# One of 32 experts kept outside the weight ring, the lora tile loaded earlier, and two norms computed in one pass

**Trace summary.** The page is one execution under the profiler, slowest core; times in us unless marked ns, Lnnn a source line. Parts: engine busy times, 40 slices in busy tenths (PEclk is TensorE's granted clock), DMA queues, the critical chain, the costliest instruction groups (busy, mean ns, idle before and its releaser), DMA issues. The chain is left out here.

```text
span 1448.8 us, 17188 instructions
## 1 busy us (share of the span) xinstructions
PE 1173.2 (81%) x7198; PEld 755.9 (52%) x7198; DVE 427.1 (29%) x917; ACT 231.1 (16%) x421; POOL 41.9 (3%) x45
## 2 busy tenths in 40 slices
PE   5999675678878777878783599999779949998895
PEld 2786565222222222222222387689778837576874
DVE  1347424210110001010102623865550240246122
ACT  2041212000000000000001210423111110026121
POOL 0000000100000000000001100000000000000000
PEclk9999786799999999999996799999889969999897
DMA  9946814499999999999995044310013313332110
GB/s 368 330 152 216 312 58 166 194 420 428 426 427 426 428 428 427 427 427 427 426 386 178 33 147 143 116 59 3 3 45 106 126 58 116 116 117 87 55 62 29
DMA packets 75706, 322.44 MB, mean 223 GB/s; under 512 B 9216, under 2 KB 10240, under 8 KB 63104
## 3 DMA queue, kind: packets, MB, share of 16 engines
q1 hardware_dynamic: 72512, 311.10, 54.3%
q0 software_dynamic: 3136, 10.49, 1.9%
HBM read 309.25 MB, written 12.32 MB: 222 GB/s over the span
## 5 line engine op out<-in xcount | busy, mean ns | idle before, releaser
L454 PE MATMUL bank<-work,ring 128*128 128x256 f32 x1536 | 346.8, 387 | 21.6 <-DVE work L1871 5.8
L454 PEld LDWEIGHTS bank<-work,ring 128*128 128x128 f32 x1536 | 296.4, 194 | 71.2 <-issue 12.7
L643 PE MATMUL bank<-ring,work 128*64 128x512 f32 x1024 | 251.3, 643 | 38.7 <-DMA ring<-in_w_up 25.2
L643 PEld LDWEIGHTS bank<-ring,work 128*64 128x64 f32 x1024 | 77.7, 141 | 190.4 <-issue 168.4
L657 PE MATMUL bank<-ring,work 128*64 128x512 f32 x512 | 116.9, 598 | 16.5 <-DVE work L1614 16.5
L1611 DVE TENSOR_TENSOR work<-bank,work 128x256 f32<-128x256 f32 x32 | 13.6, 425 | 316.1 <-ACT work L1118 316.1
L657 PEld LDWEIGHTS bank<-ring,work 128*64 128x64 f32 x512 | 33.9, 136 | 78.9 <-issue 54.8
L273 DVE RECIPROCAL rst<-root 128x256 f32<-128x256 f32 (+1 forms) x12 | 22.6, 1886 | 131.2 <-ACTq L284 131.2
L454 PE MATMUL bank<-xt,ring 128*128 128x256 f32 x256 | 56.3, 380 | 2.7 <-DVE xt L1836 2.2
L1618 DVE COPY work<-bank 128x512 f32<-128x512 f32 x32 | 22.1, 692 | 121.6 <-PE bank L657 121.6
L729 PE MATMUL bank<-ring,work 128*128 128x512 f32 x128 | 55.8, 594 | 0.8 <-issue 0.8
(11 more groups left out here) (392 smaller groups left out, 1161.8 us busy)
## 6 DMA issues: line engine op xcount, KB each, us to landing
ring<-in_w_gate SPq DMA_DIRECT2D x32, 2048.0 KB, 17.7
ring<-in_w_up SPq DMA_DIRECT2D x32, 2048.0 KB, 22.1
ring<-in_w_down SPq DMA_DIRECT2D x32, 2048.0 KB, 22.6
ring<-in_ada_w SPq DMA_DIRECT2D x12, 2048.0 KB, 12.2
ring<-in_a_w_in SPq DMA_DIRECT2D x8, 2048.0 KB, 8.0
ring<-in_w_in SPq DMA_DIRECT2D x5, 2048.0 KB, 17.1
yrow_scratch<-work SPq DMA_DIRECT2D x64, 128.0 KB, 21.7
ring<-in_ple_gate SPq DMA_DIRECT2D x4, 2048.0 KB, 7.9
```

Source lines behind the costliest of these rows:

```text
L454: last = pe.matmul(bank[:, j * T:(j + 1) * T], w[:, c, fs[i + j] * P:(fs[i + j] + 1) * P], rhs[:, c, :], start=(c == 0), stop=(c == nc_ - 1))
L643: last = pe.matmul(psum[2 + p_][64 * half:64 * half + 64, :], x_c, gate_up[:, c, half], start=(c == 0), stop=(c == DC - 1))
```

**Old kernel.**

| | before |
|---|---|
| time, median of 3 | 1453.52 us (1451.19 to 1457.12) |
| profiled execution: time / span | 1450.96 us / 1448.8 us |
| TensorE busy (matmul) | 1173.2 us, 81% |
| VectorE / ScalarE / GpSimd busy | 427.1 / 231.1 / 41.9 us |
| mean granted TensorE clock | 0.92 |
| DMA moved | 322.44 MB, mean 223 GB/s |
| expert loop (first gate matmul to last down matmul) | about 266 to 766 us of the span |

**Task.**

```python
def first_block(...):
    ...
        y = hierarchical_moe(h, ...)          # per expert: (silu(x @ w_gate[e]) * (x @ w_up[e])) @ w_down[e]
        x = x + g_f * y
    return rms_norm(x, final_norm_g)          # first norm

def second_block(x, ...):
    h = x
    for i in range(DEPTH_2):
        xn = rms_norm_2(h, norm_pre[i])       # second norm, directly on the first one's result
        if i < N_A:
            y = rwkv7_time_mix(xn, ...)       # xmix = xn + (x_prev - xn) * mu; lora and r, k, v, g projections
        ...
        h = h + rms_norm_2(y, norm_post[i])   # h, the output of the first norm, is used again here
```

**Change tried.**

- Expert 16's three matrices get places of their own in the work buffer. They are loaded right behind expert 1's, before the loop starts, and expert 16 is still taken seventeenth. The ring carries the other 31; from expert 17 on the two halves of the ring change their parity. The buffers `yg` and `comb` share the place of expert 16's gate and up; the zeroes for the spare rows come from `xet[1]` instead of `yg`.
- The first tile of the second block, `lora`, is loaded ahead of the last expert's row store; all other tiles still wait until the rows have been gathered.
- The final norm and the next norm are computed in one pass. The squares of x and of x times the final gain go through TensorE together; the second norm's variance is the second sum times the square of the first norm's reciprocal root; `xn` is formed directly from x with the product of both gains. The scaling of `xt` by the final norm is done later, behind the fourth blend.

```diff
-        RMS_PARTS = [2, 1, 1, 1] + [2] * 8
+        RMS_PARTS = [2, 1, 1, 1, 2, 3, 0] + [2] * 5
...
-                    ("yg", 4096), ("comb", 2048),
...
+        RESIDENT = 16
+        resident = work[:, work_size - 2 * SLOT:]
+        resident_down = work[:, 0:SLOT]
+        mo.update(carve([("yg", 4096), ("comb", 2048)], at=work_size - 2 * SLOT))
+        resident_loaded = sem("resident_loaded")
...
             body(0, 0)
             body(1, 1)
-            with eng.Fori(1, EXPERTS // 2) as i:
+            with eng.Fori(1, RESIDENT // 2) as i:
                 body(2 * i, 0)
                 body(2 * i + 1, 1)
+            body(RESIDENT, 0, stays=True)
+            with eng.Fori(RESIDENT // 2, EXPERTS // 2 - 1) as i:
+                body(2 * i + 1, 1, later=True)
+                body(2 * i + 2, 0, later=True)
+            body(EXPERTS - 1, 1, later=True)
...
-            total[n % 3] += 16 * len(parts) + (16 * (EXPERTS // 2) if n < 3 else 0)
+            total[n % 3] += 16 * len(parts) + (16 * (EXPERTS // 2 - 1) if n < 3 else 0)
...
-            def main(e, p_):
+            def in_ring(slots):
+
+                return ring[:, slots[0] * SLOT:(slots[0] + 2) * SLOT], ring[:, slots[2] * SLOT:(slots[2] + 1) * SLOT]
+
+            def main(e, p_, stays=False, later=False):
                 seen = e // 2 if isinstance(e, int) else (e - p_) // 2
-                loaded = [(slot_loaded[k], moe_base[k] + 16 + 16 * seen) for k in expert_slots[p_]]
-                expert(e, p_, expert_slots[p_], (gathered[p_], 16 + 16 * seen), loaded, weights_used)
+                rows = gathered[p_], 16 + 16 * seen
+                if stays:
+                    expert(e, p_, resident, resident_down, rows, [(resident_loaded, 48)] * 3, None)
+                    return
+                q = 1 - p_ if later else p_
+                turn = (e - 1 - q) // 2 if later else seen
+                loaded = [(slot_loaded[k], moe_base[k] + 16 + 16 * turn) for k in expert_slots[q]]
+                expert(e, p_, *in_ring(expert_slots[q]), rows, loaded, weights_used)
...
-            pe_rms(5, [[sq[:, c, :] for c in range(DC)]])
+            bank = banks.open(pe, "rms5")
+            before = sum(RMS_PARTS[:5])
+            for g, (buf, parts) in enumerate(((sq, (1, 2)), (conv, (3, 3)))):
+                for c in range(DC):
+                    if c in (0, DC // 2):
+                        pe.wait_ge(rms_squares, before + parts[c // (DC // 2)])
+                    last = pe.matmul(bank[:, g * T:(g + 1) * T], ones, buf[:, c, :], start=(c == 0), stop=(c == DC - 1))
+            last.then_inc(*banks.filled())
...
-            pe_rms(6, [[sq[:, c, :] for c in range(DC)]])
...
+            act.wait_ge(yrow_cleared, 16)
...
             act.wait_ge(*R.at("x2"))
             act_squares(m["sq"], xt[:])
-            act_rms(5, T)
-
-            act.wait_ge(*R.at("final"))
-            act_squares(m["sq"], xt[:])
-            act_rms(6, T)
+            for c in range(DC):
+                ins = act.activation(conv[:, c, :], xv[:, c, :], ACT.Square, scale=par("final_norm_g", c, 1))
+            ins.then_inc(rms_squares, 1)
+            act.wait_ge(*banks.ready("rms5"))
+            act.wait_ge(rms_ready, 5)
+            act.activation(root[:, 0:T], banks["rms5"][:, 0:T], ACT.Sqrt, scale=1.0 / D, bias=con("eps")).then_inc(rms_root, 1)
+            act.wait_ge(rms_variance, 1)
+            act.activation(root[:, 0:T], var[:, T:2 * T], ACT.Sqrt, scale=1.0 / D, bias=con("eps")).then_inc(rms_root, 1)
...
             dve.nop().then_inc(*R.mark("x2"))
-            dve_rms(5, T)
-            for c in range(DC):
-                ins = dve.scalar_tensor_tensor(out=xv[:, c, :], in0=xv[:, c, :], scalar=par("final_norm_g", c, 1), in1=rst[:, 0:T],
-                                               op0=ALU.mult, op1=ALU.mult)
-            ins.then_inc(*R.mark("final"))
-
-            dve.wait_ge(*R.at("final"))
+            link(dve.tensor_tensor(both_gains[:], par("final_norm_g"), par("norm_pre_2", 0, DC), ALU.mult))
             dve.memset(gn_eps[:], 64e-5)
             full = work[:, 0:2056].rearrange("p (c t) -> p c t", c=DC)
             link(dve.memset(full[:, :, 0:1], 0.0))
             xn, dx = full[:, :, 1:T + 1], chunks(w_["dx"], 8)
-            dve_rms(6, T)
+            final_rstd, scaled = var[:, 0:T], var[:, T:2 * T]
+            dve.wait_ge(rms_root, 6)
+            dve.reciprocal(final_rstd, root[:, 0:T]).then_inc(rms_ready, 1)
+            dve.wait_ge(rms_ready, 6)
+            link(dve.tensor_tensor(rst[:, 0:T], final_rstd, final_rstd, ALU.mult))
+            dve.tensor_tensor(scaled, banks["rms5"][:, T:2 * T], rst[:, 0:T], ALU.mult).then_inc(rms_variance, 1)
+            dve.wait_ge(rms_variance, 1)
+            dve.nop().then_inc(*banks.release("rms5"))
+            dve.wait_ge(rms_root, 7)
+            dve.reciprocal(rst[:, 0:T], root[:, 0:T]).then_inc(rms_ready, 1)
+            dve.wait_ge(rms_ready, 7)
+            link(dve.tensor_tensor(rst[:, 0:T], rst[:, 0:T], final_rstd, ALU.mult))
             for c in range(DC):
-                ins = dve.scalar_tensor_tensor(out=xn[:, c, :], in0=xv[:, c, :], scalar=par("norm_pre_2", c, 1), in1=rst[:, 0:T],
+                ins = dve.scalar_tensor_tensor(out=xn[:, c, :], in0=xv[:, c, :], scalar=both_gains[:, c:c + 1], in1=rst[:, 0:T],
                                                op0=ALU.mult, op1=ALU.mult)
             ins.then_inc(*W.mark("xn"))
...
             blend(2, 0)
             dve.wait_ge(*banks.ready("lora1"))
             blend(3, 1)
+            for c in range(DC):
+                ins = dve.scalar_tensor_tensor(out=xv[:, c, :], in0=xv[:, c, :], scalar=par("final_norm_g", c, 1), in1=final_rstd,
+                                               op0=ALU.mult, op1=ALU.mult)
+            ins.then_inc(*R.mark("final"))
...
+            dve.wait_ge(*R.at("final"))
             add_normed(7, tmp[0], "norm_post_2", 0).then_inc(*W.mark("attn_in"))
...
-            pool.memset(mo["yg"], 0.0).then_inc(yg_zero, 1)
+            pool.memset(xet[1], 0.0).then_inc(yg_zero, 1)
-            pool.wait_ge(*R.at("final"))
+            pool.wait_ge(*R.at("x2"))
...
-            def load_expert(e, p_, which=range(3)):
+            def load_expert(e, q, which=range(3), skipped=0):
                 for k in which:
                     name = ("w_gate", "w_up", "w_down")[k]
-                    dst = ring[:, expert_slots[p_][k] * SLOT:(expert_slots[p_][k] + 1) * SLOT]
+                    dst = ring[:, expert_slots[q][k] * SLOT:(expert_slots[q][k] + 1) * SLOT]
                     if isinstance(e, int):
-                        sp.wait_ge(*tile_used(MOE_TILE + 3 * e + k - RING))
+                        sp.wait_ge(*tile_used(MOE_TILE + 3 * (e - skipped) + k - RING))
                     else:
-                        sp.wait_ge(weights_used, 3 * e + (MOE_USED + k - RING + 1))
-                    load_matrix(name, e, dst, slot_loaded[expert_slots[p_][k]])
+                        sp.wait_ge(weights_used, 3 * e + (MOE_USED - 3 * skipped + k - RING + 1))
+                    load_matrix(name, e, dst, slot_loaded[expert_slots[q][k]])
...
             load_expert(0, 0)
             load_expert(1, 1, range(2))
+            load_matrix("w_gate", RESIDENT, resident[:, 0:SLOT], resident_loaded)
+            load_matrix("w_up", RESIDENT, resident[:, SLOT:], resident_loaded)
...
             sp.wait_ge(yg_zero, 1)
             spare_rows = a["yrow"].rearrange("(b p) n -> b (p n)", p=SLOTS)[EXPERTS:EXPERTS + SPARE].rearrange("b (q n) -> q b n", q=P)
-            sp.dma_start(spare_rows, mo["yg"][:, 0:SPARE * 512].rearrange("p (b n) -> p b n", b=SPARE)).then_inc(yrow_cleared, 16)
+            sp.dma_start(spare_rows, xet[1].unsqueeze(1).to_broadcast([P, SPARE, 512])).then_inc(yrow_cleared, 16)
...
             load_expert(1, 1, (2,))
-            with sp.Fori(0, EXPERTS // 2 - 1) as i:
+            load_matrix("w_down", RESIDENT, resident_down, resident_loaded)
+
+            def load_post(n):
+                name, parts = post[n]
...
+                sp.wait_ge(weights_used, POST_USED + n - (5 if n < 3 else 2))
+                for at, size, rows, c, view in parts:
+                    base = slot_of[name] * SLOT + at
+                    dst = ring[0:rows, base:base + size].rearrange("p (c n) -> p c n", c=c)
+                    sp.dma_start(dst, view).then_inc(slot_loaded[slot_of[name]], 16)
+
+            def store_done(e, p_):
+                sp.wait_ge(y_copied, e + 1)
+                store_rows(e, p_, y_stored[p_])
+
+            with sp.Fori(0, RESIDENT // 2 - 1) as i:
                 for p_ in range(2):
                     load_expert(2 * i + 2 + p_, p_)
-                    sp.wait_ge(y_copied, 2 * i + p_ + 1)
-                    store_rows(2 * i + p_, p_, y_stored[p_])
+                    store_done(2 * i + p_, p_)
             for p_ in range(2):
-                sp.wait_ge(y_copied, EXPERTS - 1 + p_)
```

(64 more changed lines are left out.)

**Predicted.** It took the expert loop to be bound by late weights from expert 9 on, the DMA engines being full at 423 GB/s. Loop 12 plus norms 4, less about 1, made 15 us: 1439 us, range 1431 to 1447.

**Effect.** Faster: a run takes 1.5% less time than it did.

| | before | after |
|---|---|---|
| time, median (four runs each) | 1455.32 us (1451.19 to 1457.32) | 1434.36 us (1429.98 to 1435.76) |
| ratio to before, 95% interval | | 0.9854 (0.9822 to 0.9887) |
| profiled execution: time / span | 1450.96 / 1448.8 us | 1434.78 / 1432.7 us |
| TensorE busy, mean granted clock | 1173.2 us, 0.92 | 1166.0 us, 0.925 |
| DMA moved | 322.44 MB | 322.47 MB |

The account below looks back on a forecast made before the run.

Parts of the forecast that it names:

- The loop: Expert loop: one expert of lead lets experts 17 to 26 or so run unhindered, taking off 12 us.
- Its price: Around the expert loop: a first gather meeting expert 16's down matrix and the loop cut in two cost about 1 us.
- The norms: Behind the MoE, first scaling to end of `xn`: one pass ends `xn` some 4 us earlier.
- The lora tile: Second block's first tile, loaded earlier: worth nothing, since its matmuls wait for the blend.
- The strongest way to the other side: Before the loop: expert 16's load delays row store and first gathers 14.7 us, later lead lost; then about 1455 us.

**Why the time fell, and where the prediction was right and wrong.**

The time fell by 21 us (1455.32 to 1434.36 us). The main cause is the resident expert: with it the weights of ten experts behind it came in time, and the expert loop went from 500.8 to 490.4 us. Added alone it took 11.3 us off (1453.2 to 1441.9 us, the loop 490.1 us). The two norms in one pass are the second cause: 6.9 us less when added to the kernel that has the resident expert (1441.9 to 1435.05 us). In the other order the norms alone took 9.4 us off (1453.2 to 1443.82 us) and the resident expert 8.8 more. So the resident expert is the larger part in both orders, but the 95% intervals of the two single changes overlap (0.9898 to 0.9940 and 0.9909 to 0.9957 of the time before); it is the loop's length in the traces that ranks them. The early lora tile gives nothing that can be measured: with it back behind the gathered rows the ratio to the kernel before is 0.9865 (0.9847 to 0.9883), with it ahead 0.9854 (0.9822 to 0.9887).

**The loop, forecast 12 us, less 1: right.** The forecast took the loop to be bound by late weights from expert 9 on, with about 22.5 us of excess in ScalarE's waits for gate and up (what they last over the ordinary 7.7 us), and expected one expert of lead to relieve experts 17 to 26. The profile after shows just these ten at 7.68 to 7.72 us and the excess down by 11.7 us. In two other traces with expert 16 resident the lead ends a little later (expert 28 or 29 is the first whose weights are late), and in one of them expert 23 loses 1.6 us to the clock without a late weight. Two runs pin down the mechanism. With expert 26 resident instead, the same bytes, the loop took 495.3 us instead of 490.1 and the time was 4.3 us higher: the lead was left over when the loop ended. With only half of each down matrix loaded, all excess vanished and the loop took 478.7 us: late weights, with the half-clock matmuls behind them, were the whole of it.

**Its price, 1 us for a first gather that meets expert 16's down matrix and for the split loop: right in size, wrong in one reason.** The first gather was not held up: from its issue to the first transposes it took 3.74 us (261.61 to 265.35), against 3.86 before. The two hardly met: the matrix, issued at 249.13, moved its last packets by about 262.8 us (one more by 263.5 us), the gather its first at about 263.5 us, some 2 us behind its issue as in the kernel before. The Trainium skill, page "DMA: Bandwidth & Descriptors", section "Issuing engines are not separate DMA queues", says that DMAs of different issuing engines run on the same 16 engines and interleave; the trace agrees inside the loop, where the engines are full: there the gathers land 8.4 us behind their issue (median of 19 from 400 to 700 us, kernel before), while the 2 MB loads issued among them take 18.9 to 23.3 us. The loop lost about 1.2 us (10.46 gained of 11.7 in the waits): in its second part ScalarE waits 6.15 and 6.54 us in turn for the transposes, 5.95 and 6.55 before.

**The norms, forecast 4 us: right in direction, near in the traces, but not worked out by its own list.** The forecast dropped a scaling of 3.25, a round of squares (2.0 in the trace) and a sum of 5.98 us, 11.2 us together, and added new squares of 3.1, a second sum of about 6, a root of 0.5, a reciprocal of 1.75 us and three products: added up like that there is no gain. The traces before and after show 4.6 us (24.7 to 20.1 us from the squares to the end of `xn`): leaving out the scaling saves 3.3, the wait for a second round of squares 1.1 and the shorter sum 1.55 us, and the three products with their hand-overs cost about 1.4. The new squares run beside the matmuls, and both versions have two roots and two reciprocals. The term that was mis-sized is the sum over the squares: its second half, forecast at about 6 us on top of the first sum's 5.1, brought all 32 matmuls to no more than 9.3 to 9.5 us in three traces, because it follows at once and runs when the granted clock has risen to 1.00. In two passes each sum starts at 0.50 behind an idle stretch, and the two take 11.1 to 13.4 us in four traces; the kernel before had the shortest of them, and its second sum was at half clock only in its first part (0.50, then 0.73). So the way to the end of `xn` takes 24.7 to 27.0 us with two passes and 19.8 to 20.1 with one. Timed, the one pass alone gave 9.4 us on the kernel before (0.9909 to 0.9957) and 6.9 us on top of the resident expert. What the timed 9.4 us hold beyond the traces' 4.6 to 7.2 us stays open; the trace of the norms alone has 4 us more behind `xn`, which the other kernels with the one pass do not show.

**The lora tile, forecast nothing: right.** The lora matmuls start 5.9 us behind the end of `xn` with the early load and without it.

**Missed: 2 us between the last row copy and the gathered rows.** That gap is 13.1 us in the kernel before, 13.0 us with the norms alone and 12.4 us with half of each down matrix loaded, but 10.9 to 11.3 us in each of the four kernels with a resident expert. Nothing in the forecast touched it. In the three traces with the long gap a load of program code of 0.02 MB falls among the last packets of the expert's row store, and the store's last five packets move 3.0 to 4.2 us behind the row copy; in the four others no code is loaded there, all its packets have moved by 2.75 us, and the gather starts 1.3 to 1.8 us earlier. All seven traces agree, but no run moved the code load by itself. That the last expert outside the loop shifts it is an inference.

**The strongest way to the other side, expert 16's 6.3 MB not fitting before the loop, did not happen:** the stretch ahead of the loop carried 411 GB/s where it had carried 147, and the way to the first gate matmul stayed at 42.8 us. The forecast of 1439 us was 5 us too high. It took 15 us off 1453.5 us; the two traces differ by 16.1 us, so the total was near there partly by luck: the loop gave 10.5 for 11, the norms 4.6 for 4, the missed gap 2.2, and a first stretch that the change does not touch took 1.3 back. The other 5 of the timed 21 us stand in no trace: the profiled execution of the kernel before was its fastest, with 1450.96 us where the timed ones took 1451.19 to 1457.32.

**What to carry to other kernels.**

Where a ring of loads and a chain of engines run at nearly the same pace, look for the first iteration that waits: it tells how long a lead lasts. Here one expert of lead lasted for ten to twelve experts; in the kernel before an expert took 16.0 us from expert 9 to 29, where the weights came late, and 14.9 us ahead of that. A piece loaded in an idle stretch ahead of the loop pays only if it is used early enough for the iterations behind it to spend the lead: here ten experts later it was worth 5 us less in the loop. And count a short wait of TensorE twice, since the matmuls behind it may start at half clock (7 of 16 did here, for 1.5 to 1.6 us each); for the same reason two short sums in one go cost less than two apart. Where a gap changes that the edit did not touch, look whether a load of program code shares the DMA engines with the transfer that the gap waits for.

**What the runs showed of the hardware.**

That half of the price of late weights was the clock was not expected: with all weights in time the same 1024 gate and up matmuls took 240.6 us instead of 251.3, about as much again as the 11.4 us of plain waiting. But a late weight does not always bring it (7 of 16 waits in the kernel before), and once it came without one (9.04 us behind an ordinary gap of 0.87 us). A gather of one expert's rows landed 3.6 to 3.8 us behind its issue where hardly any load was moving, and 8.4 us behind it in the loop, where loads moved 423 GB/s. And one load of program code of 0.02 MB among a store's last packets went with a store that ended 1.3 to 1.8 us later, in three traces of seven.
